# Spreading the own-column projections of a decoder layer over its attention stage, with deeper weight rings

## What was changed

Six things change together.

1. `EARLY_OWN` falls from 44 to 20. The early stage has 88 halves in place of 136. The own halves stand evenly, 1 or 2 behind each key or val half.
2. All 64 key pieces fall in the first four attention steps, 16 each. The other 28 steps have the 28 own chunks, 2 halves each.
3. `ring1` gets 4 more slots, 7 in all, once the last key is done with (`MORE_FROM`), in memory of the activations that no key needs any more.
4. Six late chunks are put between the own loads (`LATE_AT`), and `ring2` has 13 slots; slots 6 to 12 are freed one by one by attention steps. ACT and DVE split the first two late halves in step 31. The late stage uses the five split buffers in another order.
5. The cmp results go to bank 4 in place of the two result banks, with a semaphore of their own.
6. Three bias rows in place of two, so that a row can be asked for one head, or one FOX step, sooner.

Some late buffers, and the loads of `xo_tok` and `gfin`, move in memory and in time.

```diff
-EARLY_OWN = 44
+EARLY_OWN = 20
...
+wide_ = sum(half_[0] != "cmp" for half_ in kv_halves_)
+n_ = 0
 for half_ in kv_halves_:
     HALVES.append(half_)
-    if half_[0] == "key" and n_ < keys_:
-        HALVES += own_halves_[n_ * Q_HALVES // keys_:(n_ + 1) * Q_HALVES // keys_]
+    if half_[0] != "cmp":
+        HALVES += own_halves_[n_ * len(own_halves_) // wide_:(n_ + 1) * len(own_halves_) // wide_]
         n_ += 1
...
-RING2, SPLIT2 = 10, 5
+RING2, SPLIT2 = 13, 5
...
+KEY_STEPS = 4
+N_KEY_PIECES = sum(HALVES[n_][0] == "key" for n_, _ in PIECES)
 def first_piece(a):
-    return len(PIECES) * a // N_STEPS
+    if a <= KEY_STEPS:
+        return N_KEY_PIECES * a // KEY_STEPS
+    return N_KEY_PIECES + (len(PIECES) - N_KEY_PIECES) * (a - KEY_STEPS) // (N_STEPS - KEY_STEPS)
...
+TAIL = LAST_HALF["key", N_KEY - 1] + 1
+IN_H = 6
+LATE_AT = {TAIL + 6 + 7 * i_: i_ for i_ in range(5)}
+LATE_AT[TAIL + 48] = 5
+MORE1, MORE_FROM = 4, TAIL + RING1
...
+def row_free(i):
+    return 3 * i + 3 if i < HEADS else N_NSA + i - HEADS + 1
...
+            if n == MORE_FROM:
+                sp.wait_ge(kv_used, ORD[TAIL - 1] + 1)
+            if n in LATE_AT:
+                if LATE_AT[n] == 5:
+                    sp.wait_ge(score_done, N_NSA)
+                late_load(LATE_AT[n])
...
+        for n in range(IN_H, len(LATE)):
+            if n == 6:
+                sp.wait_ge(pv_done, N_NSA)
             if n == 7:
+                sp.wait_ge(score_done, N_NSA + HPG)
+            if n == 8:
+                sp.wait_ge(pv_done, N_NSA + HPG)
+            if n == 9:
                 sp.wait_ge(kv_lo, N_KV)
                 sp.wait_ge(raw_used, N_RAW)
-            if n == 8:
-                sp.wait_ge(pv_done, N_NSA)
-            if n == 9:
+            if n == 12:
                 sp.wait_ge(pv_done, N_STEPS)
...
         def val_half(n, i, half):
             if i == 0 and half == 0:
-                pe.wait_ge(q_kept, 4)
-                pe.wait_ge(logf_ok, 1)
+                pe.wait_ge(after_ok, 1)
+                pe.wait_ge(c1_ok, 2)
...
-        pool.dma_start(bias[0:Q], bias_rows(0, 2)).then_inc(bias_in, 16)
+        pool.dma_start(bias[0:Q], bias_rows(0, ROWS)).then_inc(bias_in, 16)
```

More of the change, by code:

```diff
@@ L96 @@
 N_KV = len(HALVES) - N_RAW
-RESULTS = [(k_, i_) for k_, i_, h_ in HALVES if h_ == 1 and ((k_ == "own" and i_ % 4 == 3) or (k_ == "cmp" and i_ % 2 == 1))]
+RESULTS = [(k_, i_) for k_, i_, h_ in HALVES if h_ == 1 and k_ == "own" and i_ % 4 == 3]
 RES_OF = {r_: n_ for n_, r_ in enumerate(RESULTS)}
@@ L188, in build @@
     BIAS_AT = used[0]
-    bias = place("bias", [P, 2, SEQ])
+    bias = place("bias", [P, ROWS, SEQ])
     q_t = place("q_t", [P, 2 * HEADS, Q])
@@ L394, in cmp_half @@
         def cmp_half(n, i, half):
-            r, bank = res_bank("cmp", i)
-            if half == 0 and i % 2 == 0:
+            if half == 0 and i == 0:
                 pe.wait_ge(key_kept, 4)
-                pe.wait_ge(res_kept, r - 1)
+                pe.wait_ge(r_ok, 1)
             slot, loaded = ring1_slot(n)
@@ L607, in _ @@
             scores(a)
-            piece(first + 1)
+            if first + 1 < end:
+                piece(first + 1)
             if a >= 1:
@@ L845, in attend @@
                   accum_out=st[0:Q, 2 + a % 2:3 + a % 2]).then_inc(exp_done, 1)
-        n = EARLY_HALVES
-        for a in range(N_STEPS):
-            to = min(halves_done(a) + AHEAD, len(HALVES))
-            run(n, to)
-            n = to
-            attend(a)
-        take(len(HALVES) - 1)
-        def late_high(n):
-            b = n % SPLIT2
+        def late_high(n):
+            b = LATE_BUFFER[n % SPLIT2]
+            if n == 0:
+                act.wait_ge(kv_used, ORD[LAST_HALF["key", N_KEY - 1]] + 1)
+            elif n <= SPLIT1:
+                act.wait_ge(kv_used, N_KV - SPLIT1 + n)
+            elif n < SPLIT2:
+                act.wait_ge(logit_ok, N_STEPS)
             slot, loaded = ring2_slot(n // 2)
@@ L916, in late_run @@
                     late_take(n - LAG)
-        n = 0
+        n, m = EARLY_HALVES, 0
+        for a in range(N_STEPS):
+            to = min(halves_done(a) + AHEAD, len(HALVES))
+            run(n, to)
+            late_run(m, late_made(a))
+            n, m = to, late_made(a)
+            attend(a)
+        take(len(HALVES) - 1)
+        n = m
         for a in range(N_STEPS, N_STEPS + 2):
@@ L1116, in logits @@
                 w = N_CMP if b == CMP else SEQ
-                if b == CMP and h >= 2:
-                    dve.wait_ge(bias_in, 16 * h)
-                row = bias[0:Q, h % 2, :]
+                if b == CMP and h >= ROWS:
+                    dve.wait_ge(bias_in, 16 * (h - ROWS + 2))
+                row = bias[0:Q, (h if b != FOX else HEADS + h) % ROWS, :]
                 if b == FOX:
@@ L1133, in logits @@
                     fox_bias(STEPS[a + 1][0])
-        n = EARLY_HALVES
-        for a in range(N_STEPS):
-            to = min(halves_done(a) + AHEAD, len(HALVES))
-            finish(a)
-            run(n, to)
-            n = to
-            logits(a)
         def late_low(n):
@@ L1230, in late_run @@
                     late_take(n - LAG)
-        n = 0
+        n, m = EARLY_HALVES, 0
+        for a in range(N_STEPS):
+            to = min(halves_done(a) + AHEAD, len(HALVES))
+            finish(a)
+            run(n, to)
+            late_run(m, late_made(a))
+            n, m = to, late_made(a)
+            logits(a)
+        n = m
         for a in range(N_STEPS, N_STEPS + 3):
```

130 lines of the change are left out of this document (71 added, 59 removed).

## What the kernel has to compute

```
h   = rms_norm(x)
q_n, k/v of cmp, slc, win (2 groups), gates, q_f, k_f, v_f, forget logits, m_a, m_b = split(h @ w_in)
A   = 8 heads: gated sum of three attentions (compressed blocks, selected, window), with a T5 bias
B   = 8 heads: softmax(q.k/sqrt(d) + cum[t] - cum[s]) @ v, causal          (FoX)
x   = x + (sigmoid(m_a) * (A @ P_A) + sigmoid(m_b) * (B @ P_B)) @ W_out
u,v = split(rms_norm(x) @ W_up)                  (2 x 5632 columns)
x   = rms_norm(x + (gelu(causal_dwconv3(u)) * v) @ W_down)
```

## The kernel as it stood

| | |
|---|---|
| runs, median (lowest to highest) | 1126.59 us (1125.26 to 1201.01), 3 runs |
| profiled execution, its own time | 1126.63 us |
| its span on the slowest core (core 5) | 1124.6 us; the other cores 1112.1 to 1124.0 |
| mean granted TensorE clock by core | 0.976 to 0.983 of full speed |
| busy shares of the span | PE 93%, DVE 64%, ACT 54% |
| moved by DMA | 270.78 MB, 241 GB/s in the mean |

### Profiler output for the unedited kernel

The page is one execution under the profiler, slowest core; times in us unless marked ns, Lnnn a source line. Parts: engine busy times, 40 slices in busy tenths (PEclk is TensorE's granted clock), DMA queues, the critical chain, the costliest instruction groups (busy, mean ns, idle before and its releaser), DMA issues.

```text
span 1124.6 us, 12355 instructions; the slowest of 8 cores (1112.1 to 1124.6 us)
## 1 busy us (share of the span) xinstructions
PE 1042.3 (93%) x4644; PEld 687.3 (61%) x4644; DVE 716.0 (64%) x976; ACT 606.0 (54%) x760; POOL 15.9 (1%) x33
## 2 busy tenths in 40 slices
PE   4889899799999999999997999789999999999995
PEld 3666667576676676777774665455555555555553
DVE  3563433344444444444465998789989888888886
ACT  3733343234343434333244777787777667766774
POOL 1100000000000000000000000000000000000000
PEclk9999999999999999999997999899999999999998
DMA  8924556457666666222229999999999999999992
GB/s 263 276 97 142 184 166 208 155 180 194 189 191 195 179 197 198 72 85 66 78 97 313 339 344 336 346 346 335 344 337 344 338 341 344 338 337 348 336 352 104
DMA packets 50470, 270.78 MB, mean 241 GB/s; under 512 B 6272, under 2 KB 6528, under 8 KB 28201
## 3 DMA queue, kind: packets, MB, share of 16 engines
q1 hardware_dynamic: 46976, 256.40, 69.1%
q10 hardware_dynamic: 1805, 9.68, 2.7%
q0 software_dynamic: 1632, 3.94, 1.4%
HBM read 269.43 MB, written 0.56 MB: 240 GB/s over the span
## 4 chain that ended last, share of the span: by engine, by line
PE 47%; DMA 26%; DVE 17%; ACT 7%; issue 2%; ACTq 0%; DVEq 0%; SPq 0%
DMA ring<-in_w_up_v 11%; PE bank L373 10%; PE bank L374 10%; DVE w_lo L1146 10%; PE bank L375 10%; DMA ring<-in_w_own 4%; PE bank L443 3%; PE bank L444 3%; PE bank L445 3%; DMA ring<-in_w_val 3%; DVE w_lo L977 3%; DMA x<-in_x_all 2%; ACT w_hi L749 2%; DMA ring<-in_w_up_u 2%; PE bank L406 2%
## 5 line engine op out<-in xcount | busy, mean ns | idle before, releaser
L1146 DVE TENSOR_TENSOR w_lo<-ring,w_hi 128x1024 fp32r<-128x1024 f32 x328 | 383.0, 1219 | 58.2 <-ACT w_hi L860 57.1
L860 ACT ACTIVATE w_hi<-ring 128x1024 fp32r<-128x1024 f32 x328 | 331.3, 1053 | 72.7 <-DMA ring<-in_w_up_v 21.6
L977 DVE TENSOR_TENSOR w_lo<-ring,w_hi 128x1024 fp32r<-128x1024 f32 x152 | 185.1, 1224 | 203.6 <-ACT w_hi L749 202.9
L749 ACT ACTIVATE w_hi<-ring 128x1024 fp32r<-128x1024 f32 x152 | 159.7, 1057 | 214.4 <-PE bank L445 76.0
L373 PE MATMUL bank<-w_hi,ho_hi 128*66 128x512 f32 (+1 forms) x608 | 243.6, 401 | 10.5 <-DVE w_lo L977 5.7
L374 PE MATMUL bank<-w_lo,ho_hi 128*66 128x512 f32 (+1 forms) x608 | 240.2, 395 | 0.0
L375 PE MATMUL bank<-w_hi,ho_lo 128*66 128x512 f32 (+1 forms) x608 | 239.8, 394 | 0.0
L373 PE MATMUL bank<-h_hi,w_hi 128*128 128x512 f32 x256 | 115.9, 453 | 27.6 <-DVE h_lo L972 15.8
L373 PEld LDWEIGHTS bank<-w_hi,ho_hi 128*66 128x66 f32 (+1 forms) x608 | 83.0, 137 | 74.2 <-DVE w_lo L977 11.4
L375 PEld LDWEIGHTS bank<-w_hi,ho_lo 128*66 128x66 f32 (+1 forms) x608 | 83.1, 137 | 58.5 <-issue 1.0
L374 PEld LDWEIGHTS bank<-w_lo,ho_hi 128*66 128x66 f32 (+1 forms) x608 | 83.1, 137 | 53.9 <-issue 1.7
(11 more groups left out here) (200 smaller groups left out, 843.6 us busy)
## 6 DMA issues: line engine op xcount, KB each, us to landing
ring<-in_w_own SPq DMA_DIRECT2D x96, 512.0 KB, 5.0
ring<-in_w_up_u SPq DMA_DIRECT2D x44, 1024.0 KB, 26.8
ring<-in_w_up_v SPq DMA_DIRECT2D x44, 1024.0 KB, 25.3
ring<-in_w_down SPq DMA_DIRECT2D x44, 1024.0 KB, 25.8
ring<-in_w_key SPq DMA_DIRECT2D x32, 512.0 KB, 4.9
ring<-in_w_out SPq DMA_DIRECT2D x16, 1024.0 KB, 22.1
ring<-in_w_val SPq DMA_DIRECT2D x24, 512.0 KB, 5.2
ring<-in_w_bra SPq DMA_DIRECT2D x8, 1024.0 KB, 20.0
```

Of the source, the lines that this page charges most:

```text
L749: A(w_hi[b][:], ring1[slot][:], ACT.Copy).then_inc(kv_hi, 1)
L860: A(w_hi[b][:], ring2[slot][:, HALF * (n % 2):HALF * (n % 2) + HALF], ACT.Copy).then_inc(late_hi, 1)
L977: V.tensor_tensor(w_lo[b][:], ring1[ring1_slot(n)[0]][:], w_hi[b][:].bitcast(F32), ALU.subtract).then_inc(kv_lo, 1)
L1146: V.tensor_tensor(w_lo[n % SPLIT2][:], ring2[slot][:, HALF * (n % 2):HALF * (n % 2) + HALF], w_hi[n % SPLIT2][:].bitcast(F32), ALU.subtrac ...
```

## Measured

New time over old: 0.988, so faster.

The changed kernel takes 1117.10 us (median of 4 runs, 1114.97 to 1118.82), the four runs of the kernel before have a median of 1128.57 us. The ratio is 0.988, with a 95% interval of 0.9843 to 0.9918: 1.2% faster, within the 2% called no change. The forecast was 1105 us, with a range of 1086 to 1133. The profiled execution took 1116.49 us, with a span of 1114.7 us on core 0; the other cores ended between 1097.3 and 1113.8 us.

The account below looks back on a forecast made before the run. PE bounds the kernel until weights' arrival binds late; ACT and DVE's chain binds own steps. Late stage starts at 607.7 us, plus 495.8 is 1103.5 us span, plus 2.0 outside: 1105.5, say 1105 us; range 1086 to 1133.

Parts of the forecast that it names:

- the cycle of the chain: Own attention steps: exponential, ACT rounding, two DVE w_lo, next logits bind at 4.98 us per FOX step, above PE's 4.8.

Follow-up runs that it names:

- the lighter v chunks: Changed kernel, loading only the first half of each late-stage v chunk (v columns wrong, same instructions): 1102.75 us, ratio 0.9746 to the kernel before.
- the cut: Kernel before, loading only the first half of each late-stage v chunk (v columns wrong, same instructions): 1110.82 us, ratio 0.9753 to the kernel before.
- the first two rows of the table: One execution each of the kernel before and the changed kernel as it is; mean ends over the cores 1117.9 and 1107.9 us.
- the two groups that ran later: Changed kernel without own-step Sigmoids, Sigmoids late, no early late chunks (0.9854, 0.9866, 0.9966); then own halves clumped, 32 own chunks early, four slots (1.0037, 0.9911, 0.9938).

## Review

### What to carry to other kernels

Where the last stage uses weights faster than they can arrive, what counts is how much lies ready at its start: without its six early chunks the changed kernel was 0.3% faster than the one before, and 1.2% with them. Count that lead as DMA time still to come against compute time still to come, and take off the time in which no slot is free and DMA stands. Compare the length of such a stage only between runs with the same DMA rate. In a stage that alternates short dependent operations with bulk work on the same engines, read the cycle of the chain from one step of the trace that has the new load already; here the undisturbed steps held it to 0.01 us.

### What the runs showed of the hardware

- Cores that run the same program end up to 17 us apart (1097.3 and 1114.7 us after). In the changed kernel their late stages are 8.2 us apart (496.9 to 505.1), and 1.4 us with the lighter v chunks (489.6 to 491.0), so there that spread is one of the weights' arrival: over 80 us with DMA at 1.00 core 0 got 327 GB/s (from 620 us on) and core 4, which was 9 us ahead, 355 (from 610.8 us on). In the kernel before, the cut leaves 6.6 us of 7.3, and the early stages are up to 10.8 us apart after, so this is not the only cause.
- The rate of a stretch in which all cores stream at a DMA share of 1.00 was 340.7 GB/s a core in the mean in the first two rows of the table, and 338.7 and 338.1 in the two groups that ran later, each on one chip. What made the difference is not shown.
- A load that is issued ahead of three others in 2.6 us was there only after some 7.3 us, against a median of 5.7 for its kind. That the loads behind it slowed it is not shown.
- The table load is 1.28 us and needs no wait ahead of it: it runs while the instruction behind it still waits. In the kernel before, ACT loads at 445.54 us, and the exponential behind it waits 1.72 us more for DVE, to 448.54:

```profile
445.54 1.28 ACT L844 ACT_TABLE_LOAD   x1
```
